# A new order of work, weights laid out by partition, and an eighth weight slot

## The diff under test

- The order of work is a written list of all 98 units with the jobs behind each. The last window unit moves from place 62 to 64 in WORK (counted from 0), the second to last and the key unit stay at 48 and 51. The jobs of the selection of the best keys, four rounds behind one unit before, are spread over more units. The window and key units are loaded up to 8 places ahead of their use.
- The ring has 8 slots. Memory for it comes from tiles that now share places. The early slot and the last slots may hold window units too. A slot outside the ring is preferred by one place, and the early slot may be used once more in the state-space part.
- The weights lie in memory partition by partition: a unit is 128 rows of 8 KB, each 97 rows from the next, and no longer one piece of 1 MB. The first unit has an array of its own.
- The identity, fold, power and step patterns, 448 columns of the constants, are made by GpSimd and VectorE.
- The last unit but one is loaded in two pieces, the last in three (before: the last in two).
- The job fold stands at another place of the order, and so do the key bias and other small jobs.

```diff
-RING = 7
+RING = 8
...
-OWN_BEHIND = (4, 7, 3, 10, 5, 12, 11, 7)
-PE_DELAY = (0, 1, 2, 3, 7, 3, 1, 3)
-SPLIT_AHEAD = (6, 5, 5, 4, 7, 3, 4, 2, 7)
-ROWS_AHEAD = (5, 3, 3, 7)
-STEPS = {"first": ("first", 0, (0, 0, 0, 2, 3),
-             ("own_sum", "heads", "angles", "tables", "params")),
-         "q": ("q", 1, (2, 2),
-             ("q_out", "q_turn")),
-         "qidx": ("qidx", 1, (0, 2),
-             ("qidx_out", "qidx_turn")),
-         "powers": ("first", 0, (8, 9, 13, 13, 19, 19, 21, 24, 24),
-             ("vd0", "vm0 vd1", "vs0", "vm1 vd2", "vs1", "vm2 vd3", "vs2", "vm3", "vs3")),
-         "ssm": ("u", 0, (0, 4, 9, 10, 11, 11, 12, 13, 13, 17, 19, 19, 20, 25, 26, 26, 29),
-             ("sums", "u_out", "V0 V1", "V2 V3", "V4 V5", "V6 V7", "b_make", "c_make", "b_turn0 b_turn1", "state", "u_turn", "wave", "bu0 bu1",
-              "bu2 bu3", "z0", "z1", "y")),
-         "keys": ("key", 0, (1, 2, 4, 4, 4, 4, 4, 5, 8, 8, 8, 8, 8, 9, 11, 11),
-             ("keys_raw", "key_turn", "kidx_turn", "logit0 logit1", "logit2 logit3", "logit4 logit5", "logit6 logit7", "fold", "topk0",
-              "topk1", "topk2", "topk3", "topk4", "topk5", "topk6", "topk7 bias")),
-         "attention": ("kv", 0, (0, 5, 6, 7, 7, 7, 8),
-             ("kv_out", "k_turn0 k_turn1", "score0 score1 score2 score3", "turn0 turn1", "turn2 turn3 pv0 pv1", "pv2 pv3", "a_turn"))}
+PLAN = (
+    "u params angles", "qidx rates", "qidx", "qidx vd0 own_sum", "qidx tables heads", "qidx", "qidx vm0", "u", "qidx", "qidx qidx_out", "q", "q",
+    "q vd1", "u", "q vm1 vd2", "q sums qidx_turn vs0 q_out", "q vs1", "q", "q vm2 vd3", "u vm3 vs2", "ag", "ag", "ag", "ag", "ag vs3", "ag u_out V0",
+    "ag ag_out", "ag b_make V1 V2", "sg V3 V4", "sg V5", "kv V6 c_make b_turn0", "sg b_turn1", "sg V7", "m0", "m0 state u_turn q_turn sg_out wave",
+    "m0", "m0", "m0", "kv", "m0 sg_turn bu0", "m0 bu1", "m0 bu2 m0_out bu3", "m1", "m1", "m1", "m1 z0", "m1 z1", "m1", "kv", "m1 y", "m1",
+    "key m1_out", "m2 keys_raw key_turn", "m2 kidx_turn", "m2 logit0 logit1 logit2 logit3", "m2 logit4 logit5 logit6", "m2", "m2 logit7",
+    "m2 fold topk0 topk1 topk2", "m2", "m3", "m3", "m3", "m3 topk3", "kv topk4 topk5 m2_out", "m3", "m3",
+    "m3 topk6 kv_out k_turn0 topk7 bias k_turn1 score0 score1", "m3 score2 score3 turn0 m3_out turn1 turn2 pv0 glu_out", "glu turn3 pv1", "so0",
+    "so0 pv2 pv3 so0_out", "so1 a_turn so1_out", "so1", "ao0", "ao0 gain", "ao0 ao0_out", "ao0", "ao1", "ao1 ao1_out m_turn0", "ao1", "ao1", "wo0",
+    "wo0", "wo0 m_turn1 wo0_out", "wo0", "wo0", "wo0", "wo0", "wo0", "wo1", "wo1", "wo1 wo1_out", "wo1", "wo2 end_part", "wo2", "wo2",
+    "wo2 wo2_out end")
+LOAD_AHEAD = (0, 6, 4, 4, 8, 6, 6, 6, 1)
+SPLIT_AHEAD = (6, 3, 8, 4, 10, 8, 6, 3, 8)
+ROWS_AHEAD = (5, 8, 1, 7)
+SPARE = 1
+LAST_PIECES = (((0, 1024), (1024, 2048)), ((0, 1024), (1024, 1536), (1536, 2048)))
...
+    count, work, after = {}, [], []
+    for line in PLAN:
+        stream, *jobs = line.split()
+        count[stream] = count.get(stream, -1) + 1
+        work.append((stream, count[stream]))
+        after.append(jobs)
+    load = list(work)
+    for unit, ahead in zip(WINDOW + [("key", 0)], LOAD_AHEAD):
+        at = load.index(unit)
+        load.remove(unit)
+        load.insert(max(at - ahead, 0), unit)
+    return load, work, after
+
+
+LOAD, WORK, AFTER = orders()
+BANKED = [s for s, i in WORK if i == 0 and s not in ("u", "kv")]
...
     last = WORK_AT[WINDOW[-1]]
     free = [-1] * (RING + 1) + [last] * LATE_SLOTS + [Y_AT + 1] * LAST_SLOTS
-    slot, behind, turn, turns = [], [], [], [0] * len(free)
+    slot, behind, turn, turns, in_gap = [], [], [], [0] * len(free), -1
     for unit in LOAD:
-        if WORK_AT[unit] >= U_OUT:
-            free[RING] = max(free[RING], Y_AT + 1)
-        n = free.index(min(free[:RING] if unit in SPLITS else free))
+        at = WORK_AT[unit]
+        if at >= U_OUT:
+            free[RING] = max(free[RING], V_AT + 1 if at <= STATES_AT - GAP else Y_AT + 1)
+        n = min((i for i in range(len(free)) if free[i] < at and (unit not in SPLITS or not RING < i <= RING + LATE_SLOTS)),
+                key=lambda i: free[i] - (SPARE if i >= RING and unit != LOAD[0] else 0))
+        if n == RING and V_AT < at <= STATES_AT:
+            in_gap = at
         slot.append(n)
         behind.append(free[n])
         turns[n] += unit != SPLITS[0]
         turn.append(turns[n])
-        free[n] = WORK_AT[unit]
-    return slot, behind, turn
-
-
-SLOT, BEHIND, TURN = slots()
-
-
-def small_steps():
...
-AFTER = small_steps()
+        free[n] = at
+    return slot, behind, turn, in_gap
...
-    ident, fold = row[:, None] == row[None, :], row[:, None] % OWN == row[None, :] % OWN
-    power, steps = np.broadcast_to(P - 1 - row, (P, P)), np.broadcast_to(np.arange(OWN), (P, OWN))
-    freq = np.broadcast_to(np.concatenate(freqs), (P, HEAD_HALF + IDX_HALF))
-    return [a.astype(np.float32) for a in (ident, fold, power, steps, freq)]
+    return [np.broadcast_to(np.concatenate(freqs), (P, HEAD_HALF + IDX_HALF)).astype(np.float32)]
 
...
-    w_units = np.empty((len(in_units), P, UNIT), np.float32)
+    w_units = np.empty((P, len(in_units), UNIT), np.float32)
+    w_first = np.empty((P, UNIT), np.float32)
     for n, (stream, i) in enumerate(in_units):
         w = whole[stream]
         k = UNIT // w.shape[2]
-        w_units[n] = w[:, k * i:k * i + k, :].reshape(P, UNIT)
+        w_units[:, n, :] = w[:, k * i:k * i + k, :].reshape(P, UNIT)
         if (stream, i) == SPLITS[0]:
-            w_units[n] = w_units[n].reshape(P, UNIT // 512, 512).transpose(1, 0, 2).reshape(P, UNIT)
+            w_first = np.ascontiguousarray(w_units[:, n, :].reshape(P, UNIT // 512, 512).transpose(1, 0, 2).reshape(P, UNIT))
     steps = np.repeat(given["log_dt"][0].reshape(PAIRS, 2), STATE, axis=1)
...
-                elif n == len(LOAD) - 1:
-                    half = UNIT // 2
-                    sp.dma_start(slot_at(SLOT[n])[:, 0:half], w_units[in_units, :, 0:half]).then_inc(unit_loaded[SLOT[n]], 16)
-                    sp.dma_start(slot_at(SLOT[n])[:, half:], w_units[in_units, :, half:]).then_inc(last_half_loaded, 16)
+                    sp.dma_start(slot_at(SLOT[n])[:, 0:KD * IDX_DIM], w_key).then_inc(unit_loaded[SLOT[n]], 16)
+                elif n >= len(LOAD) - 2:
+                    for j, (a, b) in enumerate(LAST_PIECES[n - len(LOAD)]):
+                        here, landed = slice(a, b), last_loaded[n - len(LOAD)][j - 1] if j else unit_loaded[SLOT[n]]
+                        sp.dma_start(slot_at(SLOT[n])[:, here], w_units[:, in_units, here]).then_inc(landed, 16)
+                    in_units += 1
                 else:
-                    sp.dma_start(slot_at(SLOT[n]), w_units[in_units]).then_inc(unit_loaded[SLOT[n]], 16)
+                    sp.dma_start(slot_at(SLOT[n]), w_units[:, in_units, :]).then_inc(unit_loaded[SLOT[n]], 16)
                     in_units += 1
                 if n == OWN_FIRST:
...
-            pool.wait_ge(unit_used, 1)
-            pool.wait_ge(consts_made, 1)
-            for row in range(0, P, 32):
-                pool.dma_start(key_bias[row:row + 1, :], key_bias_in).then_inc(rows_loaded, 16)
-
+            nc.gpsimd.memset(ident[:, :], 1.0).then_inc(filled, 1)
+            pool.wait_ge(filled, 1)
+            nc.gpsimd.affine_select(ident[:, :], ident[:, :], pattern=[[-1, P]], compare_op=ALU.is_equal, fill=0.0, base=0, channel_multiplier=1
+                                    ).then_inc(patterns_made, 1)
+            nc.gpsimd.iota(power[:, :], pattern=[[0, 1]], base=P - 1, channel_multiplier=-1, allow_small_or_imprecise_dtypes=True).then_inc(patterns_made, 1)
+            nc.gpsimd.iota(t_steps[:, :], pattern=[[1, OWN]], base=0, channel_multiplier=0, allow_small_or_imprecise_dtypes=True).then_inc(patterns_made, 1)
...
-                    if stream == "wo2" and n == units - 1 and k == per // 2:
-                        pe.wait_ge(last_half_loaded, 16)
+                    if stream == "wo2" and n >= units - 2:
+                        for j, (a, b) in enumerate(LAST_PIECES[n - units]):
+                            if j and a == 2 * width * k:
+                                pe.wait_ge(last_loaded[n - units][j - 1], 16)
```

More of the change, by code:

```diff
@@ L117, in last_of, with step_of @@
     return max(i for (s, _), i in WORK_AT.items() if s == stream)
-def step_of(chain, job):
-    stream, _, offsets, jobs = STEPS[chain]
-    return (0 if stream == "first" else last_of(stream)) + offsets[jobs.index(job)]
+def step_of(job):
+    return next(i for i, jobs in enumerate(AFTER) if job in jobs)
 U_OUT = last_of("u")
-Y_AT = step_of("ssm", "y")
+V_AT, STATES_AT, Y_AT, GAP = step_of("V7"), step_of("z1"), step_of("y"), 3
 def slots():
@@ L146, in slots @@
         turn.append(turns[n])
-        free[n] = WORK_AT[unit]
-    return slot, behind, turn
-SLOT, BEHIND, TURN = slots()
-def small_steps():
[L156 to L176, removed]
-AFTER = small_steps()
+        free[n] = at
```

(41 more changed lines are left out.)

58 lines of the change are left out of this document (35 added, 23 removed).

## What the kernel has to compute

```python
h = rms_norm(x, g_norm)
proj = h @ w_in
q, k, v, att_gate, q_idx, k_idx, w_idx, u, ssm_gate, merge = jnp.split(proj, offsets, axis=-1)
...
# q, k, q_idx and k_idx are rotated by position
att = dsa_attention(q, k, v, q_idx, k_idx, w_idx)   # 16 index heads score the keys, the best 128 are attended to
y_a = (att * jax.nn.silu(att_gate)) @ w_att_out
s = jax.nn.gelu(s5_ssm(u, a_re, a_im, log_dt, ssm_b_re, ssm_b_im, ssm_c_re, ssm_c_im, ssm_d))
s = s * jax.nn.sigmoid(s @ w_glu + b_glu)
y_b = (s * jax.nn.silu(ssm_gate)) @ w_ssm_out
gates = jax.nn.sigmoid(merge + b_merge).reshape(bsz, l, N_BRANCH, D_MODEL)
mixed = gates[:, :, 0] * y_a + gates[:, :, 1] * y_b
return x + mixed @ w_out                            # then the final rms_norm
```

## Baseline

| what | value |
|---|---|
| time, median of 3 runs | 346.32 us |
| profiled execution's span (core 5, the slowest) | 350.3 us |
| cores' spans | 341.4 to 350.3 us |
| PE busy | 311.9 us, 89% |
| DVE busy | 180.0 us, 51% |
| ACT busy | 113.3 us, 32% |
| read from memory | 107.42 MB, 308 GB/s over the span |
| PE line 654 (own units, 128x512) | 464 matmuls of 593 ns |

### Its profile

How to read it: one execution, slowest core, us unless ns; L and a number is a source line. 1 busy time by engine, 2 the same in 40 slices (tenths; PEclk the granted TensorE clock), 3 DMA queues, 4 the chain that set the end, 5 groups by cost and what they waited for, 6 DMA issues and landing times.

```text
span 350.3 us, 4323 instructions; the slowest of 8 cores (341.4 to 350.3 us)
## 1 busy us (share of the span) xinstructions
PE 311.9 (89%) x1714; PEld 171.2 (49%) x1714; DVE 180.0 (51%) x381; ACT 113.3 (32%) x181; POOL 9.2 (3%) x22
## 2 busy tenths in 40 slices
PE   0897899799999699999998879899997989999774
PEld 0682473274773277766435545332663663343442
DVE  3822878878803443089848950456998421310001
ACT  3721922868236814210610220540030730000021
POOL 0020000000000100001010000000000200000000
PEclk9999899999999989999999989959999999999998
DMA  7999999999999999895999866999989999999992
GB/s 204 320 324 332 329 342 324 322 332 327 341 319 307 322 328 342 286 309 190 309 316 346 287 230 250 325 298 342 302 318 301 327 340 334 344 338 341 345 369 97
DMA packets 17876, 108.23 MB, mean 309 GB/s; under 512 B 2368, under 2 KB 4032, under 8 KB 5696
## 3 DMA queue, kind: packets, MB, share of 16 engines
q1 hardware_dynamic: 17040, 107.16, 92.5%
q0 software_dynamic: 672, 0.58, 0.6%
q10 hardware_dynamic: 144, 0.21, 0.2%
HBM read 107.42 MB, written 0.52 MB: 308 GB/s over the span
## 4 chain that ended last, share of the span: by engine, by line
PE 52%; DMA 32%; DVE 8%; SPq 3%; issue 2%; ACT 1%; ACTq 0%
DMA ring<-in_w_units 24%; PE bank L654 23%; DMA early_slot<-in_w_units 8%; PE window L682 5%; PE window L684 5%; PE window L683 5%; DVE score_in L1212 3%; DVE top L1211 3%; PE scratch L766 3%; PE scratch L617 1%; PE bank L696 1%; SPq L566 1%; PE window L798 1%; PE window L811 1%; PE bank L711 1%
## 5 line engine op out<-in xcount | busy, mean ns | idle before, releaser
L654 PE MATMUL bank<-ring,x_own_fm 128*64 128x512 f32 (+1 forms) x464 | 104.2, 593 | 11.0 <-DMA ring<-in_w_units 11.0
L654 PEld LDWEIGHTS bank<-ring,x_own_fm 128*64 128x64 f32 x464 | 32.4, 142 | 69.8 <-issue 55.3
L682 PE MATMUL window<-w_hi,x_hi 128*128 128x512 f32 x128 | 51.9, 405 | 10.1 <-DVE x_lo L1182 10.1
L683 PE MATMUL window<-ring_lo,x_hi 128*128 128x512 f32 x128 | 51.0, 399 | 0.0
L684 PE MATMUL window<-w_hi,x_lo 128*128 128x512 f32 x128 | 50.9, 397 | 0.0
L682 PEld LDWEIGHTS window<-w_hi,x_hi 128*128 128x128 f32 x128 | 24.8, 194 | 20.0 <-issue 13.3
L1130 DVE TENSOR_TENSOR ring_lo<-ring,w_hi 128x2048 fp32r<-128x2048 f32 x7 | 16.0, 2291 | 34.2 <-ACT w_hi L894 34.2
L684 PEld LDWEIGHTS window<-w_hi,x_lo 128*128 128x128 f32 x128 | 24.7, 193 | 5.4
L683 PEld LDWEIGHTS window<-ring_lo,x_hi 128*128 128x128 f32 x128 | 24.8, 194 | 5.0
L894 ACT ACTIVATE w_hi<-ring 128x2048 fp32r<-128x2048 f32 (+1 forms) x8 | 14.4, 1803 | 29.0 <-DMA ring<-in_w_units 15.1
L1520 DVE TENSOR_TENSOR res<-bank,g_row 128x256 f32<-128x256 f32 (+1 forms) x3 | 1.5, 513 | 30.5 <-ACT squares_out L1099 30.5
(11 more groups left out here) (308 smaller groups left out, 392.0 us busy)
## 6 DMA issues: line engine op xcount, KB each, us to landing
ring<-in_w_units SPq DMA_DIRECT2D x75, 1024.0 KB, 16.8
late_ring<-in_w_units SPq DMA_DIRECT2D x8, 1024.0 KB, 18.5
early_slot<-in_w_units SPq DMA_DIRECT2D x6, 1024.0 KB, 20.4
last_ring<-in_w_units SPq DMA_DIRECT2D x6, 1024.0 KB, 12.5
x_raw<-in_x_rest SPq DMA_DIRECT2D x6, 448.0 KB, 20.3
ring<-in_w_units SPq DMA_DIRECT2D x4, 256.0 KB, 8.1
last_ring<-in_w_units SPq DMA_DIRECT2D x2, 512.0 KB, 28.7
x_raw_first<-in_x_rest SPq DMA_DIRECT2D x2, 448.0 KB, 7.9
```

Source lines behind the costliest of these rows:

```text
L654: last = mm(bank[OWN * half:OWN * half + OWN, 0:width], stationary(stream, row), w[:, k, width * half:width * half + width], start=row == ...
L682: mm(into, x_hi[:, row, tok], w_hi[:, here], start=row == 0, stop=False)
L683: mm(into, x_hi[:, row, tok], ring_lo[:, slot, here], start=False, stop=False)
```

## Forecast, written ahead of the run

The prediction took weight transfers as the bound, with PE not far behind. Its terms summed to 8 to 10 us less work on the path, of which it took 7, giving 339.3 us, range 333 to 347 us.

## Timing with the edit

New time over old: 0.9678, so faster.

The kernel after takes 335.54 us (335.29 to 336.33 us). Its ratio to the kernel before is 0.9678, 95% interval 0.9645 to 0.9711, which is 11.1 us of 346.32 us.

The account below looks back on a forecast made before the run.

Parts of the forecast that it names:

- standstill of the DMA engines for want of a free slot: Mainly 130 to 270 us: DMA engines stand still because no slot is free, 13 us in all.
- the moved small jobs: Earlier fold and spread-out search for the largest scores: they lie beside the matmuls and count little.
- half to two thirds of the standstill, 7 to 8 us: Eighth slot, early slot free earlier, window units loaded 4 to 8 ahead: give back 7 to 8 us of 13 us.
- The late slots coming free two places later: Last window unit moves two steps later, so the four late slots come free later; hence not all standstill returns.
- PE would not follow everywhere (up to 3 us taken off): Whole kernel: PE, idle only 38 us, cannot follow everywhere; 7 us taken of a sum of 8 to 10 us.
- The rate with the new layout unchanged: Weight transfers: 8 KB rows set 97 units apart keep their rate, assumed with little ground.
- The feared loss of 3%: Weight transfers: scattered rows cost 3% of the rate, some 10 us over the span.
- Constants made on chip, 0.7 us: Patterns made on chip take 229 KB out of the transfers, 0.7 us at 315 GB/s.
- Finer pieces at the end, 0.5 to 1 us: End of the chain, two units of 16 matmuls behind a landing at 341.3: finer pieces take off 0.5 to 1 us.
- The strongest way to the other side: Scattered rows cost more than the gaps give back, 349 us; chance of slower by over 0.5% was 0.15.

## Looking back

### Why the prediction was right, and what it undersized

The prediction was 339.3 us, in a range of 333 to 347 us, from 346.32 us; measured were 335.5 us and a ratio of 0.9678, 11.1 us less. Range and direction held, the size was 4 us short.

**The main cause: standstill of the DMA engines for want of a free slot.** Weights come in units of 1 MB, and a unit is fetched only when PE (TensorE) is through with the unit that had its slot. The forecast said that the kernel waits for weights, and that the change removes time in which the transfers stand still. The runs show it. With the order of work, the number of slots and the rule for slots put back as they were, and everything else of the change kept, the kernel took 345.97 us (one execution) against 345.87 us of the kernel before beside it. With the new rule (a slot outside the ring is preferred by one place, and one of them, the early slot, is used once more), seven slots and the old order it took 0.989 of the time before (0.9835 to 0.9945); with the eighth slot added 0.976 (0.9710 to 0.9809), with the new order added instead 0.976 (two executions), with both 0.965 (0.9607 to 0.9701). The standstill (what the DMA share lacks to 1, added up from 10 to 310 us, mean of the eight cores) goes down with it: 10.3, 5.2, 4.2 or 4.6, 2.6 us. Each step is 1.1 to 1.3% of the time; the first, that of the new rule alone, rests on the one execution.

**The new rule, the eighth slot and the new order work together.** While PE computes a window unit (one that is multiplied with all tokens) for 11.2 us, more than three units can land; what fits into free slots decides whether the DMA engines go on. The eighth slot lets the queue run 8 units ahead for 7, and the early slot, used once more, 9 for eight of them. The forecast took the slots, and window units loaded further ahead, as the cure and counted the moved small jobs (an earlier fold, a spread-out search for the largest scores) as little; put back alone, the old order costs 1.1%, as much as the slot. Part of what the new order does can be seen: before, PE stands idle for 1.9 to 3.3 us at about 200 us, until VectorE has made the states of the state-space part, and the standstill from 190 to 230 us is 3.7 of the 9.9 us on the mean core. With the old order and the new slots PE is idle for 1.5 to 1.6 us there and the standstill in that stretch is 1.9 us; with both new it is 0 and 0.6 us. Which part of the new order is worth what, the places of the units or those of the jobs, no run separates.

**The term that was too small: half to two thirds of the standstill, 7 to 8 us.** The forecast counted 13 us on the slowest core and expected 7 to 8 us of it back, since the last window unit frees the four late slots (in use only from then on) two places later. Measured, the slowest core had 15.2 us and now has 2.5 us: 12.7 us, five sixths, came back. On the mean core it was 7.3 us (9.9 to 2.6 us), three quarters. That this equals the 7 to 8 us is luck, as the forecast spoke of the core with the most standstill. The time is the slowest core's, so the spread counts: its span lay 3.4 us above the mean before and 1.0 us after, 2.4 us that come straight off the time. The standstill before differed between cores from 5.6 to 15.2 us, after from 2.4 to 3.0 us. The late slots coming free two places later can't be seen: 230 to 310 us holds 0.7 us of standstill, for 1.4 us before.

**The clock goes with the spread.** The forecast had no term for TensorE's clock. Before, the granted clock was at 0.50 from 228 to 238 us on the slowest core, and six of the eight cores had such a stretch of 10 us; the two without it had spans of 343.7 and 341.4 us, against 342.2 to 350.3 us. Three cores also had 3.4 us at 0.50 right behind PE's idle time at 200 us, and these had the most standstill from 190 to 230 us: 4.4, 5.3 and 7.8 us, the other five 1.4 to 3.3 us. After, the clock stayed at 1.00 from 10 to 310 us on seven cores and was at 0.50 for 3.4 us on the eighth. From 230 to 310 us the standstill before was 0.1 and 0.5 us on the two cores without the long stretch, and 1.2 to 2.4 us on the others. The low clock doesn't stop the transfers by itself: near 40 us all eight cores had 3.4 to 6.8 us of it, with a share of 1.00. But a PE at half the clock releases slots later, so it may be part of what made some cores slow before. No run changes the clock alone, and how much of the 11.1 us it is stays open.

**PE would not follow everywhere (up to 3 us taken off): not seen.** PE's busy time was 38 us short of the span before, and is 33 us short of it now (303.9 of 337.2 us). It still waits for units for 12.0 us, for 14.4 us before, so it isn't what limits the kernel. Nothing shows that PE took any of the gain; its busy time fell by 8 us, for which the forecast had no term.

**The rate with the new layout unchanged: right in the kernel before, open in the kernel after.** Alone in the kernel before it gave 0.9985 (0.9951 to 1.0019). Taken out of the kernel after, one execution took 341.1 us against 338.0 and 339.0 us. The feared loss of 3% is not there. The busy rate of the mean core rose from 330.4 to 334.3 GB/s with the whole change, 1.2%, which over 320 us of transfers is some 3.8 us. (With the standstill's 7.3 us and 0.7 us for the bytes that would be 11.8 us, more than the 9.6 us by which the mean core's span fell between the two profiles; the standstill counts shares over 1 as 1, without which it fell by 6.5 us, and the rest of the difference is not accounted for.) No run isolates its cause: it was 331.5 GB/s with the layout alone, 332.9 and 333.5 GB/s with seven slots or the old order, 330.9 GB/s with both, and 332.8 GB/s with the old layout in the kernel after; layout and more transfers in flight may both have a part. The forecast had no such term.

**Constants made on chip, 0.7 us: not separable.** The bytes fell by 0.23 MB as counted. With slots, rule and order as before, 345.97 us against 345.87 us, no gain of it can be seen.

**Finer pieces at the end, 0.5 to 1 us: wrong.** The last unit came in three pieces instead of two, the one ahead of it in two instead of one. The end of PE's timeline, before (core 4) and after (core 3): start, duration, what, idle before and what ended it.

```profile
336.21 1.95 PE L654 MATMUL bank<-early_slot,mT 128*64 128x256 f32 x16 [0.71 <-DMA early_slot<-in_w_units]
338.51 1.08 PE L654 MATMUL bank<-last_ring,mT 128*64 128x256 f32 x8 [0.36 <-DMA last_ring<-in_w_units]
339.80 1.08 PE L654 MATMUL bank<-last_ring,mT 128*64 128x256 f32 x8 [0.21 <-DMA last_ring<-in_w_units]
```

```profile
325.11 3.03 PE L642 MATMUL bank<-ring,mT 128*64 128x256 f32 x24 [0.34 <-DMA ring<-in_w_units]
328.31 1.08 PE L642 MATMUL bank<-ring,mT 128*64 128x256 f32 x8 [0.17 <-DMA ring<-in_w_units]
329.92 1.95 PE L642 MATMUL bank<-ring,mT 128*64 128x256 f32 x16 [0.53 <-DMA ring<-in_w_units]
```

Before, PE waited for the second half of the last unit until 339.80 us and had 8 matmuls behind it; from there to the end of the span are 6.4 us. After, PE waits until 329.92 us for the first piece of the last unit, and then does all its 16 matmuls without another wait; to the end are 7.3 us. The second and third piece were there when PE came to them, 1 and 1.5 us later. The Trainium skill, in DMA: Bandwidth & Descriptors, Queues, rings and completion order, says that a copy is spread over up to 16 engines and that copies needn't complete in the order of their issue. No run here shows pieces that change places; the trace agrees only so far, that the second and third piece caused no wait of their own behind the 0.53 us for the first. The forecast had read core 5, where PE waits for the last unit but one and finds the last unit there too, and starts on them 9.0 us before the end. Cores 1, 3 and 7 were like it, cores 0, 2, 4 and 6 like core 4. Counted from the end of the transfers instead (the first 1 us window with a share under 0.5), the mean core took 8.0 us before and 8.4 us after. Nothing was gained there.

**The strongest way to the other side** was slower transfers by the rows of a unit lying apart in memory, 349 us. No run shows any of it: 0.9985 with the new layout as the only change, and a busy rate of 331.5 GB/s for 330.4 GB/s.

### What to carry to other kernels

Where transfers bound a kernel and a few long units stop the release of slots, count how many units the queue may run ahead (from the slot table) and compare it with what lands during the longest unit; one more slot, a new rule by which one slot is used again, and a new order of units and small jobs each gave about 1% here, and the gains added up. Look as well for places where PE itself waits for another engine, as here 1.9 to 3.3 us for VectorE, and for a granted clock that falls behind them: both can put off the release of slots. Read the standstill on all cores, not on the slowest alone or as an average: the time is the slowest core's, and a narrower spread was worth 2.4 us. The smaller constants and the new layout showed no gain while the queue stood still for slots, so such changes are better measured after the slots are mended.

### What was not expected of the hardware

- Behind 3.28 us in which PE was idle the granted clock fell to 0.50 for 3.4 us (the slowest core of the kernel before). Where the order of work leaves no such gap, it stayed at 1.00 at that place on all cores, with eight slots and with seven.
- The level of a whole series differs: the unchanged kernel before took 345.7 to 347.8 us in two series and 349.2 to 353.7 us in two others, over 1%, and the busy rate of the kernel after was 337.2 GB/s on six cores in one profile and 334.3 GB/s in the other. A profile may come from another level than the times beside it.
- The small pieces at the end didn't hold PE up one after the other: PE's only wait in the last unit is for its first piece, and the DMA share fades: 0.91, 0.58, 0.31 and 0.08 in the windows of 1 us from 327 to 331 us (core 3), where before it went 0.94, 0.33, 0.03 (core 4). What makes it fade is open.
